# Opening stage of a hybrid attention block: packed small loads, another load order, another split of h between the engines

**Trace summary.** The page is one execution under the profiler, slowest core; times in us unless marked ns, Lnnn a source line. Parts: engine busy times, 40 slices in busy tenths (PEclk is TensorE's granted clock), DMA queues, the critical chain, the costliest instruction groups (busy, mean ns, idle before and its releaser), DMA issues.

```text
span 732.6 us, 9994 instructions; the slowest of 8 cores (718.2 to 732.6 us)
## 1 busy us (share of the span) xinstructions
PE 672.9 (92%) x3592; PEld 560.5 (77%) x3592; DVE 430.1 (59%) x956; ACT 247.4 (34%) x538; POOL 210.4 (29%) x296
## 2 busy tenths in 40 slices
PE   0577799999999999999999999999999999999793
PEld 0025565889888888888888888888888888888672
DVE  4248975556455634663565366636473637389977
ACT  1013654323232323333332333333333333347301
POOL 1003333114131413132323222322223232314842
PEclk9988999999999999999999999999999999999897
DMA  6697210101010101010101010100010000137241
GB/s 154 176 318 258 102 43 30 58 1 59 0 59 1 58 1 57 1 59 5 54 0 58 14 46 1 58 27 31 15 45 30 30 30 30 30 98 275 59 144 57
DMA packets 22065, 47.11 MB, mean 64 GB/s; under 512 B 5760, under 2 KB 5888, under 8 KB 22016
## 3 DMA queue, kind: packets, MB, share of 16 engines
q1 hardware_dynamic: 22016, 46.47, 19.8%
HBM read 45.42 MB, written 1.05 MB: 63 GB/s over the span
## 4 chain that ended last, share of the span: by engine, by line
PE 83%; DVE 8%; SPq 4%; DMA 2%; issue 2%; ACT 1%; POOL 1%; DVEq 0%
PE proj L1346 18%; PE proj L1348 17%; PE proj L1347 17%; PE st L1419 10%; PE po L1457 9%; SPq L464 2%; PE misc L1442 2%; DMA w_ada_sb<-in_w_ada 2%; DVE h_hi L867 1%; PE st L1272 1%; PE po L1462 1%; DVE k_t L906 1%; PE misc L1427 1%; PE proj L1360 1%; PE proj L1361 1%
## 5 line engine op out<-in xcount | busy, mean ns | idle before, releaser
L1346 PE MATMUL proj<-h_hi,w_hi 128*128 128x512 f32 (+1 forms) x640 | 267.4, 418 | 8.0 <-POOL h_lo L541 6.2
L1348 PE MATMUL proj<-h_hi,w_lo 128*128 128x512 f32 (+1 forms) x640 | 237.4, 371 | 0.0
L1347 PE MATMUL proj<-h_lo,w_hi 128*128 128x512 f32 (+1 forms) x640 | 236.9, 370 | 0.0
L1346 PEld LDWEIGHTS proj<-h_hi,w_hi 128*128 128x128 f32 x640 | 121.1, 189 | 26.9 <-POOL h_lo L541 8.2
L1348 PEld LDWEIGHTS proj<-h_hi,w_lo 128*128 128x128 f32 x640 | 120.7, 189 | 21.3
L1347 PEld LDWEIGHTS proj<-h_lo,w_hi 128*128 128x128 f32 x640 | 121.4, 190 | 13.6
L565 POOL TENSOR_TENSOR sums<-scores 128x256 f32<-128x256 f32 x15 | 11.1, 739 | 368.6 <-ACT scores L688 368.6
L572 POOL TENSOR_TENSOR sums<-scores,sums 128x224 f32<-128x224 f32 (+6 forms) x210 | 105.6, 503 | 23.3
L1419 PE MATMUL st<-q_pad,k_t 128*128 128x64 f32 (+7 forms) x512 | 92.9, 304 | 0.8 <-ACT q_pad L649 0.6
L1419 PEld LDWEIGHTS st<-q_pad,k_t 128*128 128x128 f32 x512 | 82.6, 189 | 12.1 <-issue 0.7
L1085 DVE TENSOR_TENSOR scores<-scores,misc 128x512 f32<-128x512 f32 (+3 forms) x120 | 45.6, 448 | 62.5 <-PE misc L1436 62.5
(11 more groups left out here) (207 smaller groups left out, 759.8 us busy)
## 6 DMA issues: line engine op xcount, KB each, us to landing
w_raw<-in_w_blocks SPq DMA_DIRECT2D x32, 512.0 KB, 3.3
w_ada_sb<-in_w_ada SPq DMA_DIRECT2D x16, 512.0 KB, 13.8
early_hi<-in_x SPq DMA_DIRECT2D x8, 512.0 KB, 12.7
w_raw<-in_w_ada SPq DMA_DIRECT2D x8, 512.0 KB, 4.1
y_t<-in_x SPq DMA_DIRECT2D x4, 512.0 KB, 9.8
v<-in_x SPq DMA_DIRECT2D x4, 512.0 KB, 10.6
late_lo<-in_w_out SPq DMA_DIRECT2D x4, 512.0 KB, 7.4
late_hi<-in_w_out SPq DMA_DIRECT2D x4, 512.0 KB, 6.9
```

The source lines that it names most:

```text
L1346: pe.matmul(out_ap, w_hi[:, b % 2, k, :], hi, start=(k == 0), stop=False)
L1347: pe.matmul(out_ap, w_hi[:, b % 2, k, :], lo, start=False, stop=False)
L1348: ins = pe.matmul(out_ap, w_lo[:, b % 2, k, :], hi, start=False, stop=(k == KT - 1))
```

**Old kernel.**

| what | value |
|---|---|
| measured time, median of 3 | 732.79 us |
| profiled execution, its own time | 734.37 us |
| span of its slowest core (core 0) | 732.6 us |
| TensorE busy | 672.9 us (92%) |
| VectorE, ScalarE, GpSimd busy | 430.1, 247.4, 210.4 us |
| chain that ended last | TensorE 83%, VectorE 8%, SyncE's queue 4%, DMA 2% |
| first projection matmul starts | 63.57 us |
| packets under 512 B | 5760 of 22065 |
| VectorE copy of 128x512 out of PSUM | 690 ns |

**Computes.**

```python
shift, scale, gate = jnp.split(jax.nn.silu(c) @ w_ada + b_ada, 3, axis=-1)
h = _layernorm(x) * (1.0 + scale) + shift            # x: 2048 x 1024
proj = h @ w_in                                      # 1024 x 4104
aq, ak, av, ag, bq, bk, bv, bg, bf = jnp.split(proj, offsets, axis=-1)
ya = _diff_attention(aq, ak, av, rel_bias, lam, lam_init, norm_g)     # 4 heads, two maps each
log_f = jax.nn.log_sigmoid(bf + b_forget)
yb = _forgetting_attention(bq, bk, bv, log_f)                         # 8 heads
y = jnp.concatenate([ya * jax.nn.silu(ag), yb * jax.nn.silu(bg)], axis=-1) @ w_out
x = _layernorm_affine(ALPHA * x + gate * y, ln_g, ln_b)
```

**Change tried.** The small inputs are put on the host into two arrays: "columns" (c, the bias of shift and scale, the forget bias, the norm gain; 33 floats for each partition, one load) and "early" (the forget weights and the four lambda rows; 320 floats for each partition, one load). w_ada arrives in the order in which it is loaded, 4 KB for each partition and load. The load order was: chunk 0, constants, all 16 modulation weights with the small ones between, weight block 0, chunk 1, chunk 2. It becomes: chunk 0, constants, 8 modulation weights, weight block 0, early, chunk 1, the other 8, chunk 2. Chunk 3 gets a place of its own (where w_ada lay) and is loaded when the modulation sums are done, where it had waited for the transposes of chunk 1. h_hi is computed on VectorE directly from the PSUM transpose; ScalarE still writes "modulated", which the subtraction reads. h_lo is VectorE's for k = 0 to 3, 5 and 7 of chunk 0, and GpSimd's elsewhere. In chunks 1 to 3 VectorE normalises one tile of four and ScalarE three; statistics and normalisation of the next chunk stand earlier in VectorE's program. K of chunk 0 begins its matmuls of k = 0 to 3 between the sums of the second modulation half.

```diff
         def x_slot(ch, j):
+            if ch == NC - 1:
+                return late_lo[:, :, ch * CH + j * P:ch * CH + (j + 1) * P]
...
+        def norm_on_dve(ch, j):
+            return j < (TPC // 2 if ch < 1 else 1)
...
         def lo_on_dve(t):
             ch, k = divmod(t, KT)
-            return k in (1, 3) if ch == 0 else k % 3 == 1
+            return ch == 0 and (k < KT // 2 or k % 2 == 1)
...
+            sp.dma_start(columns_sb[:, :], columns).then_inc(columns_in, 16)
             load_x(0)
             sp.dma_start(consts_sb[:, :], consts).then_inc(consts_in, 16)
...
-            for n in range(2 * KT):
-                half, k = divmod(n, KT)
-                src = w_ada[k * P:(k + 1) * P, 0:2 * DM].rearrange("p (s h n) -> p s h n", s=2, h=2)
-                sp.dma_start(w_ada_sb[:, half, k], src[:, :, half, :]).then_inc(ada_in[n], 16)
-                if n < len(small):
-                    small[n]().then_inc(small_in, 16)
+            def load_ada(half):
+                for k in range(KT):
+                    sp.dma_start(w_ada_sb[:, half, k], w_ada[half, k]).then_inc(ada_in[half * KT + k], 16)
+            load_ada(0)
             load_block(0)
+            sp.dma_start(early_sb[:, :], early_cols).then_inc(early_in, 16)
             load_x(1)
+            load_ada(1)
             load_x(2)
...
-            sp.wait_ge(xt_done, 2 * KT)
+            sp.wait_ge(ada_rows, 2)
+            sp.wait_ge(ada_acc, 2 * KT)
             load_x(3)
...
             def split_h_hi(t):
                 ch, k = divmod(t, KT)
                 dve.wait_ge(mod_done, t + 1)
-                dve.tensor_copy(h_hi[:, k, ch * CH:(ch + 1) * CH], modulated[t % 4]).then_inc(hi_done, 1)
+                dve.tensor_scalar(h_hi[:, k, ch * CH:(ch + 1) * CH], st[t % 3][:, :], scale1[:, k:k + 1], shift[:, k:k + 1], ALU.mult, ALU.add).then_inc(hi_done, 1)
...
-            sum_scale(KT)
             modulation(0)
+            split_w_lo(0)
             lambda_products()
-            for n in range(1, KT):
-                if n % 2 and n // 2 < KT // 2:
-                    split_h(n // 2)
-                sum_scale(KT + n)
+            for k in range(KT // 2):
+                split_h(k)
+                sum_scale(KT + 2 * k)
+                sum_scale(KT + 2 * k + 1)
             lambdas()
             modulation(1)
-            split_w_lo(0)
...
             for ch in range(1, NC - 1):
-                for n in range(TPC):
-                    half_stats(ch + 1, n)
                 for k in range(KT):
                     split_h(ch * KT + k)
                     if k < TPC:
-                        half_stats(ch + 1, TPC + k)
-                    if k == 4:
+                        half_stats(ch + 1, 2 * k)
+                        half_stats(ch + 1, 2 * k + 1)
+                    if k == TPC:
                         statistics(ch + 1)
-                deviation(ch + 1)
-                normalize(ch + 1)
+                    if k == KT - 2:
+                        deviation(ch + 1)
+                        normalize(ch + 1)
...
                 def before_k(k):
-                    if ch == 0 and k == 1:
+                    if ch == 0 and k < KT // 2:
+                        shift_step(KT + 1 + 2 * k)
+                        if k < KT // 2 - 1:
+                            transpose_x(4 + k)
+                            shift_step(KT + 2 + 2 * k)
+                    if ch == 0 and k == KT // 2:
+                        modulation_columns(1)
                         transpose_x(KT - 1)
```

More of the change, by code:

```diff
@@ L49 @@
 SEL = P // N_BUCKETS
+COLUMNS = 3 * KT + B_HEADS + 1
 def bucket(rel):
@@ L146, in pair_width, with build @@
     return NQ - 2 * OWN * p
-def build(nc, x, x_own, c, w_blocks, w_bf, w_out, rel_bias, lam_q1, lam_k1, lam_q2, lam_k2, norm_g, b_forget,
-          w_ada, b_ada, ln_g, ln_b, consts, selectors, out):
+def build(nc, x, x_own, columns, early_cols, w_blocks, w_out, rel_bias, w_ada, w_gate, b_gate, ln_g, ln_b, consts,
+          selectors, out):
     ctx = ExitStack()
@@ L191, in build @@
             bf_w = early.enter_context(nc.sbuf_tensor("bf_w", [P, KT, BF_COLS], F32R))
-            bf_raw = early.enter_context(nc.sbuf_tensor("bf_raw", [P, KT, B_HEADS], F32))
-            lam_rows = early.enter_context(nc.sbuf_tensor("lam_rows", [P, 4, QK], F32))
+            early_sb = early.enter_context(nc.sbuf_tensor("early_sb", [P, KT * B_HEADS + 4 * QK], F32))
             sel_sb = early.enter_context(nc.sbuf_tensor("sel_sb", [P, NEAR // SEL, P], F32))
@@ L207, in build @@
         decay = sb("decay", [P, NTT, B_HEADS])
-        forget_b = sb("forget_b", [P, B_HEADS])
-        c_col = sb("c_col", [P, KT])
+        columns_sb = sb("columns_sb", [P, COLUMNS])
+        c_col, ada_bias = columns_sb[:, 0:KT], columns_sb[:, KT:3 * KT]
+        forget_b, norm_raw = columns_sb[:, 3 * KT:3 * KT + B_HEADS], columns_sb[:, 3 * KT + B_HEADS:COLUMNS]
+        bf_raw = early_sb[:, 0:KT * B_HEADS].rearrange("p (k h) -> p k h", k=KT)
+        lam_rows = early_sb[:, KT * B_HEADS:].rearrange("p (i n) -> p i n", i=4)
         silu_c = sb("silu_c", [P, KT])
-        ada_bias = sb("ada_bias", [P, 2 * KT])
         shift = sb("shift", [P, KT])
@@ L231, in build @@
         misc = [bank(f"misc{i}") for i in range(2)]
-        c_in = sem("c_in")
+        columns_in = sem("columns_in")
         consts_in = sem("consts_in")
-        bias_in = sem("bias_in")
-        small_in = sem("small_in")
+        early_in = sem("early_in")
         rel_zero = sem("rel_zero")
         ada_acc = sem("ada_acc")
-        bf_in = sem("bf_in")
         sel_in = sem("sel_in")
@@ L333, in x_slot, with x_half, x_tile, normalized @@
             return home[:, (j % 2) * DM:(j % 2 + 1) * DM].rearrange("p (a b) -> p a b", a=2)
+        def x_half(ch, j, i):
+            n = KT // 2 if ch == NC - 1 else 1
+            return x_slot(ch, j)[:, i * n:(i + 1) * n, :]
+        def x_tile(ch, j, k):
+            if ch == NC - 1:
+                return x_slot(ch, j)[:, k, :]
+            return x_slot(ch, j)[:, k // 4, (k % 4) * P:(k % 4 + 1) * P]
+        def norm_on_dve(ch, j):
+            return j < (TPC // 2 if ch < 1 else 1)
+        def normalized(ch, on_dve):
+            return sum(norm_on_dve(u, j) == on_dve for u in range(ch + 1) for j in range(TPC))
         def shift_row(half):
@@ L442, in load_x @@
                     t = ch * TPC + j
-                    sp.dma_start(x_slot(ch, j), x[t * P:(t + 1) * P, :].rearrange("p (a b) -> p a b", a=2)).then_inc(x_in[t], 16)
+                    sp.dma_start(x_slot(ch, j), x[t * P:(t + 1) * P, :].rearrange("p (a b) -> p a b", a=KT if ch == NC - 1 else 2)).then_inc(x_in[t], 16)
             def load_block(b):
@@ L449, in load_block @@
                 sp.dma_start(w_raw[:, b % 2], w_blocks[b]).then_inc(raw_in[b % 2], 16)
-            sp.dma_start(c_col[:, :], c.rearrange("(k p) -> p k", p=P), allow_slow_non_contiguous=True).then_inc(c_in, 16)
+            sp.dma_start(columns_sb[:, :], columns).then_inc(columns_in, 16)
             load_x(0)
             sp.dma_start(consts_sb[:, :], consts).then_inc(consts_in, 16)
[L454 to L460, removed]
-            for n in range(2 * KT):
-                half, k = divmod(n, KT)
-                src = w_ada[k * P:(k + 1) * P, 0:2 * DM].rearrange("p (s h n) -> p s h n", s=2, h=2)
-                sp.dma_start(w_ada_sb[:, half, k], src[:, :, half, :]).then_inc(ada_in[n], 16)
-                if n < len(small):
-                    small[n]().then_inc(small_in, 16)
+            def load_ada(half):
+                for k in range(KT):
+                    sp.dma_start(w_ada_sb[:, half, k], w_ada[half, k]).then_inc(ada_in[half * KT + k], 16)
+            load_ada(0)
             load_block(0)
+            sp.dma_start(early_sb[:, :], early_cols).then_inc(early_in, 16)
             load_x(1)
+            load_ada(1)
             load_x(2)
@@ L490, in load_gate @@
                     sp.wait_ge(gate_acc, k - 1)
-                sp.dma_start(gate_w[k % 2], w_ada[k * P:(k + 1) * P, 2 * DM:3 * DM]).then_inc(gate_w_in[k % 2], 16)
+                sp.dma_start(gate_w[k % 2], w_gate[k]).then_inc(gate_w_in[k % 2], 16)
             def load_wo(n):
@@ L501, in _ @@
                 load_wo(n)
-            sp.dma_start(gate_b, b_ada[2 * DM:3 * DM].partition_broadcast(P)).then_inc(rows_in, 16)
+            sp.dma_start(gate_b, b_gate.partition_broadcast(P)).then_inc(rows_in, 16)
             load_gate(2)
@@ L544, in _ @@
             pool.tensor_copy(ones_r[:, :], ones[:, :]).then_inc(ones_r_ready, 1)
-            pool.wait_ge(bf_in, 16)
+            pool.wait_ge(early_in, 16)
             pool.wait_ge(bf_step, 1)
-            pool.tensor_copy(bf_w[:, :, 0:B_HEADS], bf_raw[:, :, :]).then_inc(bf_step, 1)
+            pool.tensor_copy(bf_w[:, :, 0:B_HEADS], bf_raw).then_inc(bf_step, 1)
             pool.wait_ge(bf_step, 2)
```

(59 more changed lines are left out.)

**Outcome.** Run time went up by 2.8%.

The changed kernel took 753.12 us in the median against 732.91 us for the kernel before: a ratio of 1.0276, 95% interval 1.0222 to 1.0331. It is slower. One of the four executions of each kernel fell in a slower state of the chip (817.91 and 793.55 us); it is counted in the median and left out of the ratio.

What follows compares the result with a forecast made beforehand. Up to about 130 us loads, then the split of h, were taken to bound the kernel, with TensorE full behind. From 732.8 us, 10 in the opening and 5 over three chunks gave 718 us, range 710 to 726.

Steps and rivals of the forecast that it cites:

- The slow stretch of the transfers: Opening loads: 12 to 35 us mostly at 50 to 250 GB/s; packing narrow loads into two should give some 300.
- The first half's sums end near 27 us: First modulation half: its loads are in by about 26 us, so sums end near 27 rather than after 42.5.
- The second modulation comes 12 us earlier: Opening: loads in near 47 us, last sums and column turn add 3.5; about 50.5 us against 62.3.
- Hi from PSUM costs about 0.7 us instead of 0.42 to 0.54, eight times 0.2 us a chunk: Split of h on VectorE: the added 0.2 us per tile is outweighed, leaving about 1.5 us less work per chunk.
- The order is a gain: normalisation no longer stands last: Chunks 1 and 2: the next chunk's normalisation, which waited behind VectorE's 17.3 of 20 us busy, comes earlier.
- GpSimd at 8 times 1.29 us, 10.3 us a chunk, stays below TensorE's 12.4: Chunks 1 and 2: GpSimd's subtractions for h_lo take less time per chunk than TensorE's work, an estimated 12.4 us.
- 5 us won over three chunks, 2 us lost ahead of them: Vector work before chunk 1's normalisation gives back 2 of 12 us, leaving 10; three chunks then win 5.
- The opposite way that I named: Opening: 2 MB ahead of second modulation half delay it about 8 us, GpSimd's turn adds; 738 us, slower given 0.03.
- the premise that time in the opening reaches the end: After about 130 us TensorE is full, so time won at the start should stay.

**Why the prediction was wrong.**

It said 718 us, 15 us faster; the kernel became 20 us slower (753.12 against 732.91 us, ratio 1.0276). Two points in time divide the opening: the second modulation, when shift and scale of the second 512 features are ready, and Q, ScalarE's copy of the first query projection. The main cause is VectorE's part between them: its new program order (more statistics behind each tile, and the normalisation ahead of the last tile) and the new split of h (h_hi from PSUM, h_lo of chunks 1 to 3 all on GpSimd) make each tile of h arrive later than TensorE needs it. That stretch grew from 69.0 to 83.0 us (means over the cores). With VectorE's old order alone put back it took 75.3 us and the kernel 739.6; with the old split alone 76.0 and 738.6. The second cause is one wait on TensorE: the second modulation came at 59.0 us instead of 54.1, and with the columns of the first half made ahead of the first matmul on a second-half weight it came at 53.1 and the kernel took 744.7. With all three put back the stretch took 71.5 us and the kernel 730.45, the time before (ratio 1.0002).

Step by step:

- *The slow stretch of the transfers is the doing of narrow loads, and packing removes it.* The stretch went, as forecast: 249 to 379 GB/s from 3.5 us on, and packets under 512 B fell from 5760 to 1808. By the Trainium skill, page "DMA: Bandwidth & Descriptors", section "Specifications", a transfer wants at least 512 B to run at line rate; these numbers agree with it, though the change also made the w_ada rows longer, and no run here parts the two.
- *The first half's sums end near 27 us.* Right (25.5 on the slowest core, 26.8 in the mean), but the step from there to the first modulation failed. I had not followed TensorE's own program, where a matmul on a weight of the second half precedes the columns. Before, that weight landed right behind the first half; with chunk 1 between them it lands at 36 us, and the modulation came at 40.4 us, as late as before the change. With the two statements swapped it came at 29.6.
- *The second modulation comes 12 us earlier.* This failed in two ways. The base of 62.15 us was the slowest core's; the other seven had it at 48.9 to 55.1, so that there were 3.6 us between the mean of 54.1 and my 50.5, not 12. And it came at 59.0, with TensorE's wait and, by the traces, with the shift sums placed between the K matmuls. Even with that wait gone it stayed at 53.1, and at 52.8 with order and split put back too, since the 2 MB of chunk 1 stand ahead of it. With those three put back and chunk 1 loaded behind the second half again it came at 46.4 us and the kernel took 724.69 us against 733.87 (ratio 0.9871).
- *Hi from PSUM costs about 0.7 us instead of 0.42 to 0.54, eight times 0.2 us a chunk.* It costs 0.80, and the base was wrong: 0.42 is a rounding with GpSimd idle. Before, the rounding took 0.46 us in the mean in chunk 0, but 0.84, 0.75 and 0.76 in chunks 1 to 3, up to 1.48 us where it was issued during a GpSimd subtraction, so there the length hardly changed. The place was missed too: h_hi from PSUM still waits for ScalarE's pass, so nothing of the chain is saved.
- *The order is a gain: normalisation no longer stands last.* This has the wrong sign. Put ahead of the last tile the normalisation held up that tile's h_hi; TensorE waited 2.58 us for the tile and then ran some 3 us at the lower clock, while the transposes that read the normalised tiles start only late in the logits. Two half-statistics behind each of the first four tiles made the pace 1.90 us a tile. I had counted VectorE's busy time per chunk, which did fall, and not what TensorE waits for next. Where TensorE waited for nothing, its own pace before was 1.1 us a tile (hi matmuls at 97.58 and 98.72 us). The eight tiles of chunk 1 took 10.5 us before, 13.7 in the changed kernel, and 10.2 with the old order alone put back (first matmuls, means over the cores).
- *GpSimd at 8 times 1.29 us, 10.3 us a chunk, stays below TensorE's 12.4.* No row was given for the 12.4, and a sum per chunk is of no use here: a tile goes through TensorE, ScalarE, VectorE and GpSimd one after the other with three tiles of lead. That moving the lo tiles off VectorE wins time was wrong as well: with the old share of h_lo alone put back the kernel took 747.3 us, with the old h_hi alone 748.4, neither clear of the changed kernel, and with both 738.6. So neither half of the old split wins much without the other. The traces suggest why, and no run tests it: with the old h_hi alone, roundings issued during GpSimd's subtractions take 0.68 to 0.95 us in the mean of a chunk (0.48 to 0.76 with both put back); with the old share alone, a lo tile on VectorE keeps GpSimd waiting up to 3.27 us for its next h_hi (2.61 with both put back, on one core).
- *5 us won over three chunks, 2 us lost ahead of them.* Measured: 10.5 us lost over the three (60.0 against 49.5 us from K of chunk 0 to K of chunk 3) and 3.5 in the step before (15.8 against 12.3).

The opposite way that I named (the slow stretch is not the narrow loads' doing, 738 us) was not what happened: the stretch went, and the time was above 738 us all the same. One part of it did come true: chunk 1 ahead of the second half delayed the second modulation, by 6.4 us. Behind Q nothing changed (603.0 and 603.7 us in the mean): the premise that time in the opening reaches the end was right.

**What to carry to other kernels.**

In a stage where each tile passes several engines with a few tiles of lead, count the pace of each engine per tile and what stands directly ahead of the next needed tile in its program; busy time per chunk did not tell (VectorE's fell from 17.34 to 11.10 of 20 us while the stretch grew from 69.0 to 83.0), and work moved "forward" delays whatever it is put before. When loads change order, go through every engine's program for the first instruction that reads something now late: one such matmul held back finished work for 11 us (40.4 against 29.6). Take the base of a stage from several cores, since the slowest core's opening can be an outlier (74.4 us to K of chunk 0 where the others had 61.1 to 67.3).

**What the runs showed of the hardware.**

- VectorE's rounding of a 128x512 tile from SBUF to SBUF takes 0.42 us alone, but 0.52 to 1.48 us when issued during a GpSimd subtraction, and then ends 0.28 to 0.29 us behind it, in each of the 138 such cases of the kernel before. The tiny 128x4 operation with two SBUF inputs took 1.28 us at 88.10 us beside a GpSimd subtraction that began at 88.08, and 0.16 us in the kernel before with none beside it. The hi from PSUM took 751 to 814 ns in every case. The Trainium skill, page "SBUF — State Buffer", section "Who interferes with whom", says that VectorE in a two-port mode, or with two SBUF inputs against a reading GpSimd, shares one port pair with it as an exclusive lock, the second to issue waiting for the first; the trace agrees. So PSUM as a source trades 0.4 us of length for freedom from that wait, and in chunks 1 to 3 the two came out about even (0.80 against 0.75 to 0.84 us in the mean). By the Trainium skill, page "VectorE: DVE Perf Modes", section "Why PSUM operands drop a tier", an fp32 operand in PSUM caps the operation at the single rate; 0.80 against 0.42 us agrees.
- After a wait of 2.58 us amid gaps of about 0.5 us, TensorE's 512-column matmuls took 0.63 us and began 0.43 us apart instead of 0.23 to 0.24, for about 3 us. The granted clock from 93.0 to 96.3 us was 0.52, the lower of the two levels (1.2 and 2.4 GHz); over 80 to 100 us it was 0.91 in the changed kernel, a mix of both, and 1.00 before.
